# Layer-norm statistics of a decoder layer: sums of four and of two chunks made on GpSimd ahead of the statistics matmuls

## The diff under test

The second norm's tiles go through the new step pair `two` and `quad`: GpSimd adds the squares of four chunks and the chunks themselves in float32, and its last two additions write the bfloat16 sums that one visit reads; six additions for four chunks, where two pairs had four. The first norm's second tile goes through `square` and `pair` in place of `feed`. The first norm's first-tile moments stand ahead of the second tile's chunk 1 step rather than behind it, and visits and moments of the tiles that end later are put at other places in the list.

```diff
     def paired(self, key, m, c0, w, halved):
         self.steps.append(("square", key, m, c0, w, self.unit()))
+        if key[2] == 2:
+            self.four(key, m, c0, w)
+            return
         if m % 2 == 0:
...
+    def four(self, key, m, c0, w):
+        if m % 4 == 0:
+            self.squares = []
+        self.squares.append(self.steps[-1])
+        if m % 4 == 1:
+            self.steps.append(("two", key, m // 4, c0, w) + tuple(self.squares))
+        elif m % 4 == 3:
+            self.steps.append(("quad", key, m // 4, c0, w, self.unit()) + tuple(self.squares))
+            self.sums.append((self.steps[-1], True, m == 3, m == KC - 1))
+            if m == KC - 1:
+                self.visit(self.sums, 1)
...
             if tt == 1 and m < 2:
                 u.append(("visit_to", 1 - m))
-            out.append(u + [("paired" if tt == 0 else "feed", (b, hf, 1, tt), m, tt * 512, 512, tt == 1)])
+            if tt == 1 and m == 1:
+                u.append(("mom", (b, hf, 1, 0), 0, 512))
+            out.append(u + [("paired", (b, hf, 1, tt), m, tt * 512, 512, tt == 1)])
...
         self.run(mix0)
-        self.run(mix1[:2])
-        self.put([mom(1, 0, 0)])
-        self.put(mix1[2])
+        self.run(mix1[:3])
         self.put([rstd(1, 0, 0)])
...
-                self.up_block(b, hf, 0, {3: na + [[("visit_all",)]], 5: [[mom(1, 1, 1)], [rstd(1, 1, 1)]]})
+                self.up_block(b, hf, 0, {3: na, 4: [[("visit_all",)]], 5: [[mom(1, 1, 1)]], 6: [[rstd(1, 1, 1)]]})
...
                         if tt == 1 and m == 2:
-                            self.put([mom(2, 0, 0)])
+                            self.put([("visit_all",), mom(2, 0, 0)])
...
-        return ([[]] * 4 + [[("visit_all",)], [mom(2, 1, 1)], [rstd(2, 1, 1)]] + bg
+        return ([[]] * 8 + [[("visit_all",)], [mom(2, 1, 1)], [rstd(2, 1, 1)]] + bg
                 + self.norm2_units(b, hf, 1, 512, 512, 1))
...
+        elif s[0] == "two":
+            _, key, i4, c0, w, sq0, sq1 = s
+            pool.wait_ge(m.square_ready, c.value["square", sq1])
+            a, b = m.stat_wide(sq0[5]), m.stat_wide(sq1[5])
+            nc.gpsimd.tensor_tensor(a, a, b, ALU.add).then_inc(m.pair_ready, 1)
+            for mo in (4 * i4, 4 * i4 + 1):
+                t = c.bank[y_step(key, mo, c0, w), 0]
+                pool.wait_ge(m.taken[t.bank], t.taken)
+            pool.wait_ge(m.pair_ready, c.value["pair", s] - 1)
+            nc.gpsimd.tensor_tensor(b, m.y(4 * i4, c0, w), m.y(4 * i4 + 1, c0, w), ALU.add).then_inc(m.pair_ready, 1)
+        elif s[0] == "quad":
+            _, key, i4, c0, w, buf, sq0, sq1, sq2, sq3 = s
+            done = c.value["pair", s]
+            pool.wait_ge(m.square_ready, c.value["square", sq3])
+            a, b = m.stat_wide(sq2[5]), m.stat_wide(sq3[5])
+            nc.gpsimd.tensor_tensor(a, a, b, ALU.add).then_inc(m.pair_ready, 1)
...
+            pool.wait_ge(m.pair_ready, done - 3)
+            nc.gpsimd.tensor_tensor(b, m.y(4 * i4 + 2, c0, w), m.y(4 * i4 + 3, c0, w), ALU.add).then_inc(m.pair_ready, 1)
...
+            pool.wait_ge(m.pair_ready, done - 2)
+            nc.gpsimd.tensor_tensor(m.stat_buf(buf, 0, w), m.stat_wide(sq1[5]), b, ALU.add).then_inc(m.pair_ready, 1)
+            nc.gpsimd.tensor_tensor(m.stat_buf(buf, 1, w), m.stat_wide(sq0[5]), a, ALU.add).then_inc(m.pair_ready, 1)
```

More of the change, by code:

```diff
@@ L457, in count_flags @@
                 self.up_by(k, s)
+            elif k in ("two", "quad"):
+                self.up_by("pair", s, 2 if k == "two" else 4)
             elif k in ("rden", "pair", "keysum"):
@@ L549, in count_banks @@
                 self.buffer_free[s] = seen.get(s[5])
-            elif k == "pair":
+            elif k in ("pair", "quad"):
                 self.buffer_free[s] = seen.get(s[5])
@@ L1043, in tensor_engine @@
                 key, w, buf = fed[1], fed[4], fed[5]
-                if fed[0] == "pair":
+                if fed[0] in ("pair", "quad"):
                     pe.wait_ge(m.pair_ready, c.value["pair", fed])
@@ L1580, in pool_engine @@
                                         ALU.add).then_inc(m.keysum_ready, 1)
+        elif s[0] == "two":
[14 more added lines that the diff above has]
+            nc.gpsimd.tensor_tensor(a, a, b, ALU.add).then_inc(m.pair_ready, 1)
+            for mo in (4 * i4 + 2, 4 * i4 + 3):
+                t = c.bank[y_step(key, mo, c0, w), 0]
+                pool.wait_ge(m.taken[t.bank], t.taken)
+            pool.wait_ge(m.pair_ready, done - 3)
+            nc.gpsimd.tensor_tensor(b, m.y(4 * i4 + 2, c0, w), m.y(4 * i4 + 3, c0, w), ALU.add).then_inc(m.pair_ready, 1)
+            end = c.buffer_free[s]
+            if end and end[0] == "stat":
+                pool.wait_ge(m.stat_seen, c.value["stat", end[1]])
+            elif end and end[0] == "pair":
+                pool.wait_ge(m.pair_ready, c.value["pair", end[1]])
+            elif end:
+                pool.wait_ge(m.full[c.bank[end[1]].bank], c.bank[end[1]].full)
+            pool.wait_ge(m.pair_ready, done - 2)
+            nc.gpsimd.tensor_tensor(m.stat_buf(buf, 0, w), m.stat_wide(sq1[5]), b, ALU.add).then_inc(m.pair_ready, 1)
+            nc.gpsimd.tensor_tensor(m.stat_buf(buf, 1, w), m.stat_wide(sq0[5]), a, ALU.add).then_inc(m.pair_ready, 1)
         elif s[0] == "pair":
```

## The computation

```python
def layer_norm(x, g, b):
    mu = jnp.mean(x, axis=-1, keepdims=True)
    var = jnp.mean(jnp.square(x - mu), axis=-1, keepdims=True)
    return (x - mu) * lax.rsqrt(var + LN_EPS) * g + b

# x: (16, 2048, 1024); D_FF = 2816
merged = sigmoid(ga) * branch_a + sigmoid(gb) * branch_b
x = layer_norm(DEEPNORM_ALPHA * x + g1 * (merged @ w_out), ln1_g, ln1_b)
h2 = x * (1.0 + sc2) + sh2
ffn = (silu(h2 @ w_gate) * (h2 @ w_up)) @ w_down
x = layer_norm(DEEPNORM_ALPHA * x + g2 * ffn, ln2_g, ln2_b)
```

## Baseline

| | before |
|---|---|
| time, median of 3 runs (lowest to highest) | 1951.73 us (1951.38 to 1953.27) |
| profiled execution, its own time | 1952.39 us |
| span of its slowest core | 1951.3 us |
| TensorE (PE) busy | 1865.7 us, 96% |
| VectorE (DVE) busy | 884.4 us, 45% |
| ScalarE (ACT) busy | 751.9 us, 39% |
| GpSimd (POOL) busy | 327.6 us, 17% |
| TensorE's share of the chain that ended last | 89% |
| mean granted TensorE clock, every core | 0.997 |

### Its profile

One profiled execution on the slowest core, in us unless ns is written; L12 is line 12 of the kernel. 1 busy time (PEld: TensorE's weight loads), 2 busy tenths in 40 slices (PEclk: granted clock), 3 DMA queues, 4 the chain that ended last, 5 costly groups with the idle time before them and its releaser, 6 DMA issues.

```text
span 1951.3 us, 32704 instructions; the slowest of 8 cores (1948.0 to 1951.3 us)
## 1 busy us (share of the span) xinstructions
PE 1865.7 (96%) x11343; PEld 975.6 (50%) x11520; DVE 884.4 (45%) x1446; ACT 751.9 (39%) x1307; POOL 327.6 (17%) x484
## 2 busy tenths in 40 slices
PE   1999999999999999999999999999999999999996
PEld 0666754444446544444455676444444654444444
DVE  0446553552325535524266556355232563552326
ACT  0565542641015326410157544255101542551036
POOL 1243000200014002100134300020000500201020
PEclk9999999999999999999999999999999999999998
DMA  9977544444445656556553124543443466449402
GB/s 192 233 126 128 102 107 99 76 77 74 78 77 101 152 115 119 87 114 156 86 109 66 23 46 95 119 78 65 76 87 65 88 153 139 77 70 147 76 1 87
DMA packets 60110, 193.44 MB, mean 99 GB/s; under 512 B 6960, under 2 KB 9008, under 8 KB 58672
## 3 DMA queue, kind: packets, MB, share of 16 engines
q0 software_dynamic: 38016, 136.20, 41.6%
q1 hardware_dynamic: 21936, 55.14, 9.2%
HBM read 300.24 MB, written 18.87 MB: 164 GB/s over the span
## 4 chain that ended last, share of the span: by engine, by line
PE 89%; issue 3%; DMA 3%; DVE 3%; ACT 2%; DVEq 0%; POOL 0%; ACTq 0%; SPq 0%; POOLq 0%
PE ps L885 66%; PE ps L1109 15%; PE ps L1071 2%; DMA T<-xT 1%; PE ps L1057 1%; PE ps L1082 1%; PE ps L955 1%; DVE T L1523 1%; DVE T L1516 1%; PE ps L929 1%; DMA wring<-w_ada 1%; PE ps L997 1%; DMA wfold<-u_t 1%; PE ps L960 0%; ACT sg_t L1296 0%
## 5 line engine op out<-in xcount | busy, mean ns | idle before, releaser
L885 PE MATMUL ps<-T,wring 128*128 128x512 bf16 x3129 | 702.5, 379 | 8.2 <-ACT st_t L1252 4.4
L885 PEld LDWEIGHTS ps<-T,wring 128*128 128x128 bf16 x3200 | 312.5, 98 | 383.6 <-issue 7.9
L885 PE MATMUL ps<-hT,wring 128*128 128x512 bf16 x1730 | 400.7, 381 | 19.0 <-ACT hT L1139 13.4
L1109 PE MATMUL ps<-T,wring 128*128 128x512 bf16 (+1 forms) x1446 | 309.3, 370 | 4.5 <-DVE T L1530 2.8
L1296 ACT ACTIVATE sg_t<-ps 128x512 f32<-128x512 f32 x176 | 104.0, 596 | 530.5 <-PE ps L885 524.7
L1530 DVE TENSOR_TENSOR T<-ps,sg_t 128x512 bf16<-128x512 f32 x176 | 121.0, 691 | 412.6 <-PE ps L885 366.8
L1499 DVE SCALAR_TENSOR_TENSOR T<-ps,GA,T 128x512 f32<-128x512 f32 (+1 forms) x264 | 193.7, 734 | 201.2 <-PE ps L1109 151.0
L885 PEld LDWEIGHTS ps<-hT,wring 128*128 128x128 bf16 x1792 | 172.1, 98 | 219.3 <-issue 22.7
L1109 PEld LDWEIGHTS ps<-T,wring 128*128 128x128 bf16 x1472 | 142.8, 98 | 164.5 <-issue 7.5
L885 PE MATMUL ps<-wring,hT 128*128 128x256 bf16 x1792 | 207.2, 272 | 0.7 <-ACT u_t L1199 0.6
L885 PEld LDWEIGHTS ps<-wring,hT 128*128 128x128 bf16 x1792 | 177.8, 106 | 20.2 <-issue 1.0
(11 more groups left out here) (121 smaller groups left out, 1488.7 us busy)
## 6 DMA issues: line engine op xcount, KB each, us to landing
wring<-w_gate POOLq DMA_DIRECT2D x40, 512.0 KB, 7.2
wring<-w_up POOLq DMA_DIRECT2D x40, 512.0 KB, 8.7
T<-xT SPq DMA_DIRECT2D x32, 512.0 KB, 17.5
wring<-w_down POOLq DMA_DIRECT2D x32, 512.0 KB, 8.8
T<-xT SPq DMA_DIRECT2D x14, 1024.0 KB, 13.3
outT<-T SPq DMA_DIRECT2D x56, 256.0 KB, 4.3
wring<-w_ada POOLq DMA_DIRECT2D x24, 512.0 KB, 12.3
wring<-w_pi POOLq DMA_DIRECT2D x16, 512.0 KB, 6.5
```

The lines of the kernel that those rows point to most:

```text
L885: ins = nc.tensor.matmul(out, lhsT, rhs, start=(i == 0), stop=(i == len(pairs) - 1))
L1109: ins = nc.tensor.matmul(m.psum[t.bank][:, 0:w], m.w(sl, kf, (mo % 2) * 128, 128), m.act(kf, c0, w), start=(kf == 0), stop=(kf == nf - 1))
```

## Timing with the edit

Run time went up by 1.4%.

| | before | after |
|---|---|---|
| time, median | 1951.73 us (1951.38 to 1953.27) | 1979.24 us (1977.83 to 1979.53) |
| ratio after / before | | 1.0138, 95% interval 1.0124 to 1.0152 |
| span of the profiled execution, slowest core | 1951.3 us | 1976.8 us |
| mean granted TensorE clock, by core | 0.997 | 0.994 or 0.996 |

The change made the kernel 1.4% slower.

A forecast was written before the change was run, and what follows sets the result against it. TensorE was taken to bound the kernel where the change acts; 3.1 + 4.4 + 3.0 us saved against 5.7 to 8 us of new waits, about 3 to 5 us faster: 1947.0 us, range 1941 to 1952.

The forecast's parts named there:

- a gain of 7.5: First norm, all halves: 3.1 us from fewer statistics matmuls plus 4.4 us from the vanished wait for the moments.
- a loss of 3 to 5: Second norm: 3.0 us saved on TensorE against 5.7 to 8 us of new waits for GpSimd.
- Fewer matmuls and the moments one feed sooner: First norm: 16 statistics matmuls of a half become 8, saving 3.1 us; earlier moments end a 4.4 us wait.
- slowed beside VectorE: GpSimd's additions taking 1.6 us: three halves wait 5 us each, the second tile's visit too; about 1957 us; slower 0.12.
- 3.0 us would be saved: Second norm: 8 matmuls a tile become 4; about 0.85 us saved in each of three halves, 0.4 in the last.
- would wait 1.9 to 2.7 us in three halves: Second norm: TensorE reaches the visit ahead of the moments before GpSimd's additions end; 5.7 to 8 us in all.
- neither the last half nor the second tile should wait: Second norm: the last half visits after two more up-projections and the second tile's visit is put off, so no wait.
- A wait costs its own length: Second norm: the sum counted TensorE's waits of 1.9 to 2.7 us in three halves as 5.7 to 8 us.
- Putting the second tile's visit off by four more list places costs nothing: Second norm, second tile: the visit is put off so that it should not wait; the sum had no cost for this.

## Review

### Why the prediction was wrong

The forecast was 1947 us, a gain of 3 to 5 us; measured were 1979 us, a loss of 1.4%. Of the 25.5 us that the span grew, 10.5 came in the first norms, where a gain of 7.5 was forecast; 12.1 in the second norms, where the forecast had a loss of 3 to 5; and 4.0 in one attention, where it had nothing.

**The main cause is that GpSimd's additions hold VectorE's centring and scaling in the first norm.** Before the change the second tile of that norm had copies and squares from ScalarE, and GpSimd only issued weight loads there; VectorE, which centres and scales the first tile at the same time, had no idle time from 371.0 to 382.2 us and needed 0.68 us for each. Rows of before (L1516 centres, L1523 scales, L1499 is the residual add, L1554 a weight load):

```profile
374.14 0.68 DVE L1516 TENSOR_TENSOR T<-T,st_t 128x512 f32<-128x512 f32 x1
374.74 0.68 DVE L1523 TENSOR_TENSOR T<-T,st_t 128x512 f32<-128x512 f32 x1
375.34 0.74 DVE L1499 SCALAR_TENSOR_TENSOR T<-ps,GA,T 128x512 f32<-128x512 f32 x1
...
377.37 0.53 POOL L1554 DMA_DIRECT2D wring<-w_up  x1 [3.80 <-PE ps L885]
```

The change put eight additions there in each half. In the trace after (L1533 centres, L1540 scales, L1516 is the residual add, L1641 and L1644 the additions of a pair):

```profile
373.63 1.57 POOL L1641 TENSOR_TENSOR t_t<-T 128x512 bf16<-128x512 f32 x1 [1.46 <-DVE T L1516]
373.99 1.75 DVE L1540 TENSOR_TENSOR T<-T,st_t 128x512 f32<-128x512 f32 x1
375.17 1.71 POOL L1644 TENSOR_TENSOR t_t<-t_t 128x512 bf16<-128x512 f32 x1
375.67 0.74 DVE L1516 SCALAR_TENSOR_TENSOR T<-ps,GA,T 128x512 f32<-128x512 f32 x1
376.33 1.10 DVE L1533 TENSOR_TENSOR T<-T,st_t 128x512 f32<-128x512 f32 x1
```

A scaling that began at 373.99, 0.36 us after an addition, ended at 375.74, 0.54 us behind the addition's end at 375.20. Five such operations in the first half cost 0.42 + 1.07 + 0.42 + 1.08 + 1.07 = 4.1 us on the engine that feeds the next matmuls. The Trainium skill, page "SBUF — State Buffer", section "SBUF: two separate sides", says that VectorE with two SBUF inputs and a GpSimd operation that reads SBUF take turns, and the later one waits for the whole instruction; these rows agree, and so does the residual add with an input in PSUM, which stayed at 0.74 us. With the first norm's part of the change alone the kernel took 1963.95 us, each first-norm stage 2.7 to 2.8 us longer than before; with the same matmuls at the same places but no additions it was 0.25% faster than before, stages 1.2 to 1.5 us shorter; with the additions put back where no matmul reads them it took 1962.96 us, stages 2.2 to 2.7 us longer. That difference of about 14 us is the additions' hold on VectorE, not TensorE's wait for their sums: in this last kernel too five operations of VectorE in each half are held, for 4.1 us, and each first-norm stage is 3.7 to 4.1 us longer than without the additions.

Point by point:

- *Fewer matmuls and the moments one feed sooner would save 3.1 + 4.4 us in the first norm.* This mechanism was right and its size somewhat high: the wait of 1.1 us for the moments is gone in every half, and without additions the first-norm stages gain 1.5 + 1.2 + 1.5 + 1.5 = 5.7 us. The failing step is that the sum had no term for VectorE beside GpSimd, which came to about 4.1 us in each half. Additions "slowed beside VectorE" were named only as a way to a slower time, and only in that direction; the reverse, VectorE slowed by the additions, was missed. The trace before showed both directions: in a second norm an addition beside such an operation takes 1.45 to 1.68 us instead of 1.26, and in the second sequence's attention two centrings (L1516) take 0.92 and 1.20 us beside GpSimd's sums of attention probabilities (L1577):

```profile
1029.49 1.64 POOL L1577 TENSOR_TENSOR t_t<-T 128x128 bf16<-128x128 bf16 x2 [3.45 <-ACT T L1161]
1029.92 0.92 DVE L1516 TENSOR_TENSOR T<-T,st_t 128x512 f32<-128x512 f32 x1
...
1031.57 1.75 POOL L1577 TENSOR_TENSOR t_t<-T 128x256 bf16<-128x256 bf16 x2 [0.45 <-ACT T L1161]
1031.59 1.20 DVE L1516 TENSOR_TENSOR T<-T,st_t 128x512 f32<-128x512 f32 x1
```

- *In the second norm 3.0 us would be saved, and the visit of the first tile's second sum, ahead of the moments, would wait 1.9 to 2.7 us in three halves.* That wait was 2.1 us each time, so the schedule of additions was sized well. The saving, forecast at 0.85 us in each of three halves, was if anything larger: with two additions for four chunks in place of six these stages were 1.1 to 1.3 us shorter than before. The failing step is the sentence that neither the last half nor the second tile should wait, and the silence on the first tile's first visit. Only the second tile's last visit is put off, and it did not wait; the visit of its first sum stands behind its last chunk and waited 1.1 us. The first tile's first visit waited 0.4 us, and in the last half two visits waited 0.4 us each. Six additions take longer than the 7.0 us of four chunks: a first tile's second sum took from 989.10 to 997.04, 7.9 us, the next one, with a weight load in between, 9.6 us. So the lag does not empty within the two tiles. The first two additions of that sum, its last and the weight load behind it, in the trace after:

```profile
989.10 1.27 POOL L1602 TENSOR_TENSOR t_t<-t_t 128x512 f32<-128x512 f32 x1
990.52 1.26 POOL L1607 TENSOR_TENSOR t_t<-T 128x512 f32<-128x512 f32 x1
...
995.78 1.26 POOL L1628 TENSOR_TENSOR ybs_t<-t_t 128x512 bf16<-128x512 f32 x1
996.98 0.57 POOL L1571 DMA_DIRECT2D wring<-w_qk  x1
```

- *A wait costs its own length.* This was assumed in the sum. On the slowest core the granted clock fell to 0.50 behind the wait of 2.1 us in halves 1 and 3 and stayed there for 3.4 us, which makes 1.6 us more; in half 2 it did not fall, on any core.
- *Putting the second tile's visit off by four more list places costs nothing.* Wrong: the attention of the second sequence became 4.0 us longer, 4.5 us with the second norm's part alone, and 4.8 us with GpSimd making two additions in place of six. Of the list of steps behind half 2 more normalization is then left for that attention, where VectorE and ScalarE are needed: behind its first matmul VectorE still has 11 centrings and scalings, 7 before the change. TensorE waits 2.0 us for a copy that ScalarE makes behind final scalings, and again its clock is at 0.50, for 3.4 us. The rows of after (L1320 is the final scaling, L1189 the copy out of PSUM):

```profile
1049.26 0.81 ACT L1320 ACTIVATE T<-T,prm 128x512 f32<-128x512 f32 x1 [0.35 <-DVE T L1540]
1051.41 0.82 ACT L1320 ACTIVATE T<-T,prm 128x512 f32<-128x512 f32 x1 [1.33 <-DVE T L1540]
1052.13 0.56 ACT L1189 COPY T<-ps 128x512 f32<-128x512 f32 x1
```

  ScalarE stands 1.33 us for a scaling of VectorE, which here takes 0.97 us beside GpSimd's sums of attention probabilities, and only then makes the copy. With the four places put back and two additions kept, VectorE had 7 left again, and the attention was 0.4 us shorter than before.

The account closes: first norm 10.5 us, second norm 12.1 us, the stretches behind it 3.6 us (4.0 in the attention, -0.2 twice), less the 0.7 us by which the first output projection started sooner: the span's 25.5 us.

### What to carry to other kernels

Before work goes to an idle GpSimd, look at what VectorE does in the same stretch: where VectorE is full of operations with both inputs in SBUF, GpSimd's additions beside them can be paid for on VectorE, as here, and the idle engine's time is not free. A chain of additions has to keep up with the tile it serves, with the loads that its engine issues counted in, and a visit that is put off takes its successors with it into the next stage, so price what stands there. A few tenths saved in matmuls are quickly lost to one wait of two microseconds, the more so where the clock falls behind it.

### What the runs showed of the hardware

- VectorE's operations with two SBUF inputs (128x512, float32) took 0.68 us alone and up to 1.76 us beside a GpSimd addition in the first norms, once 2.10 us in a second norm; VectorE's residual add, with an input in PSUM, kept 0.73 to 0.75 us throughout. GpSimd's additions became longer too, from 1.26 to as much as 1.79 us.
- The result's type did not matter for GpSimd's additions of float32 inputs: 1.26 to 1.29 us with float32 or bfloat16 results where VectorE did not hold them. From start to start they took 1.22 to 1.24 us, and 1.40 to 1.42 us where one waits for the one before.
- A wait of TensorE of 2.1 us, which each of eight cores had in three second norms, was followed by 3.4 us at a granted clock of 0.50 in 10 of these 24 cases: three cores in the first, none in the second, seven in the third. Behind the wait of 2.0 us in the attention it fell on all eight.
